# Order of the expert-row gathers: four v then four u, in place of one u and one v

**Profile.** How to read it: one execution, slowest core, us unless ns; L and a number is a source line. 1 busy time by engine, 2 the same in 40 slices (tenths; PEclk the granted TensorE clock), 3 DMA queues, 4 the chain that set the end, 5 groups by cost and what they waited for, 6 DMA issues and landing times.

```text
span 4739.4 us, 28774 instructions
## 1 busy us (share of the span) xinstructions
PE 2416.8 (51%) x9652; PEld 975.1 (21%) x9652; DVE 2263.4 (48%) x4955; ACT 314.7 (7%) x737; POOL 2590.4 (55%) x2429
## 2 busy tenths in 40 slices
PE   7989989989801532533533442343353253233333
PEld 4474436664300100100100110010010010000000
DVE  3215313313797466466457447447546645644400
ACT  1001113321100000000000000000000000000000
POOL 0001200001366777677777777777777767777754
PEclk8958986869855755765665665675675576555577
DMA  3001110014588999999999999999999999999988
GB/s 113 0 9 46 49 50 1 1 63 182 185 325 289 354 354 364 352 370 358 362 350 352 362 359 348 361 353 364 360 347 368 362 348 365 345 382 361 373 312 289
DMA packets 370995, 1290.17 MB, mean 272 GB/s; under 512 B 50328, under 2 KB 51160, under 8 KB 369696
## 3 DMA queue, kind: packets, MB, share of 16 engines
q0 software_dynamic: 331776, 1208.11, 68.7%
q1 hardware_dynamic: 36768, 77.91, 4.5%
q10 hardware_dynamic: 2304, 2.32, 0.2%
HBM read 1267.82 MB, written 20.09 MB: 272 GB/s over the span
## 4 chain that ended last, share of the span: by engine, by line
POOL 29%; issue 25%; PE 8%; DMA 6%; DVE 4%; another core or an unknown queue 4%; ACT 0%; SPq 0%; POOLq 0%; DVEq 0%
POOL mixo L1182 15%; POOL Wreg L1173 14%; DMA mixo<-in_peer_v,Hreg 3%; PE qp L1337 3%; PE yp L1381 3%; DVE Wreg L1452 2%; PE spp L1419 1%; DMA Hreg<-xn_scratch 1%; DMA Wreg<-in_peer_u,Xreg 1%; DMA out_y_prompt<-Hreg 1%; PE yp L1419 1%; DVE Hreg L1571 0%; DVE Xreg L1574 0%; DVE Hreg L1568 0%
## 5 line engine op out<-in xcount | busy, mean ns | idle before, releaser
L1452 DVE SCALAR_TENSOR_TENSOR Wreg<-Wreg,Hreg 128x1024 f32<-128x1024 f32 x1152 | 1410.7, 1225 | 1376.4 <-DMA Wreg<-in_peer_u,Xreg 1318.9
L1381 PE MATMUL yp<-mixo,wz 128*32 128x512 f32 x4608 | 953.5, 973 | 1897.3 <-DMA mixo<-in_peer_v,Hreg 1840.0
L1182 POOL DMA_INDIRECT mixo<-in_peer_v,Hreg x1152 | 1298.0, 1127 | 574.6 <-issue 333.9
L1173 POOL DMA_INDIRECT Wreg<-in_peer_u,Xreg x1152 | 1206.6, 1047 | 393.4 <-issue 340.6
L1381 PEld LDWEIGHTS yp<-mixo,wz 128*32 128x32 f32 x4608 | 164.1, 150 | 2632.2 <-DMA mixo<-in_peer_v,Hreg 2215.7
L322 PE MATMUL z<-Wreg,Hreg 128*128 128x512 f32 x1008 | 442.1, 595 | 1.4 <-PEq L104 1.0
L404 POOL TENSOR_SCALAR small<-small 128x8 f32<-128x8 f32 x27 | 6.2, 229 | 516.6 <-DVE small L473 516.6
L1337 PE MATMUL qp<-Rreg,Hreg 128*128 128x512 f32 x576 | 263.3, 614 | 1.2 <-ACT Hreg L1225 1.2
L322 PEld LDWEIGHTS z<-Wreg,Hreg 128*128 128x128 f32 x1008 | 189.6, 191 | 226.7 <-issue 226.6
L1195 POOL MEMSET wz<- 128x544 f32 x1 | 0.6, 552 | 384.0 <-POOLq L104 384.0
L1337 PEld LDWEIGHTS qp<-Rreg,Hreg 128*128 128x128 f32 x576 | 111.8, 199 | 154.9 <-issue 153.2
(11 more groups left out here) (218 smaller groups left out, 2246.2 us busy)
## 6 DMA issues: line engine op xcount, KB each, us to landing
Wreg<-in_peer_u,Xreg POOLq DMA_INDIRECT x1152
mixo<-in_peer_v,Hreg POOLq DMA_INDIRECT x1152
Wreg<-in_w_in SPq DMA_DIRECT2D x7, 2048.0 KB, 9.3
Rreg<-in_peer_wq SPq DMA_DIRECT2D x8, 1024.0 KB, 20.5
x_scratch<-Hreg SPq DMA_DIRECT2D x9, 512.0 KB, 2.6
xn_scratch<-mixo SPq DMA_DIRECT2D x9, 512.0 KB, 2.8
Hreg<-xn_scratch SPq DMA_DIRECT2D x9, 512.0 KB
Hreg<-x_scratch SPq DMA_DIRECT2D x9, 512.0 KB
```

Of the source, the lines that this page charges most:

```text
L1173: nc.gpsimd.indirect_dma_start(ub[:, n % NU, :], None, u_tab, bass.IndirectOffsetOnAxis(ap=idxU[:, (t % 2) * P + s:(t % 2) * P + s + 1], a ...
L1182: nc.gpsimd.indirect_dma_start(vb[:, n % NV, :], None, v_tab, bass.IndirectOffsetOnAxis(ap=idxV[:, t % 3, s:s + 1], axis=0)).then_inc(v_in ...
L1381: last = nc.tensor.matmul(yp[32 * j:32 * j + 32, 512 * c:512 * c + 512], wz[:, o:o + 32], vb[:, (4 * n + j) % NV, 512 * c:512 * c + 512], ...
L1452: nc.vector.scalar_tensor_tensor(out=ub[:, n % NU, :], in0=ub[:, n % NU, :], scalar=1.0, in1=xcur[t % 2], op0=ALU.mult, op1=ALU.mult, accu ...
```

**Starting point.**

| | before |
|---|---|
| time, median of 3 runs | 4742.62 us (4729.25 to 6508.66) |
| profiled execution's own time | 4741.19 us |
| its span | 4739.4 us |
| PE busy | 2416.8 us (51%) |
| DVE busy | 2263.4 us (48%) |
| ACT busy | 314.7 us (7%) |
| POOL busy | 2590.4 us (55%) |
| queue of the gathers (software dynamic) | 1208.11 MB, packets 68.7% of 16 engines' span |
| u gathers, L1173 | 1152, 1206.6 us busy, 1047 ns each |
| v gathers, L1182 | 1152, 1298.0 us busy, 1127 ns each |
| dots, L1452 | 1152, 1410.7 us busy, 1225 ns each |
| v matmuls, L1381 | 4608, 953.5 us busy, 973 ns each |

**Task.**

```
def peer_tokens(x, wq, keys, u, v):
    ...
    cv, ci = lax.top_k(cand, PEER_TOPK)                     # 8 heads x 16 experts
    e = (jnp.take_along_axis(i1, ci // PEER_TOPK, axis=-1) * N_KEYS
         + jnp.take_along_axis(i2, ci % PEER_TOPK, axis=-1))
    g = jax.nn.softmax(cv, axis=-1)
    ue = u[e]                                               # u, v: 16384 x 1024, float32
    ve = v[e]
    act = jax.nn.gelu(jnp.einsum('nd,nhkd->nhk', x, ue).astype(F32))
    w = (g * act).astype(x.dtype)
    return jnp.einsum('nhk,nhkd->nd', w, ve)
```

**Patch.** POOL issues the same gathers with the same waits, but in groups of four: four v of tile t-1, then four u of tile t. Before, it issued one u, then one v. Buffers, sizes, counts and the other engines' programs stay.

```
                     if t >= 1:
                         pool.wait_ge(iv_done, t)
-                    for s in range(P):
+                    for s in range(0, P, 4):
+                        if t >= 1:
+                            for i in range(4):
+                                gather_v(t - 1, s + i)
                         if t < TILES:
-                            gather_u(t, s)
-                        if t >= 1:
-                            gather_v(t - 1, s)
+                            for i in range(4):
+                                gather_u(t, s + i)
```

**Forecast.** The prediction took the DMA engines to bound the kernel where the change acts, busy 0.96. From 4742 us it took 70 us of POOL waiting won, giving about 4670 us, range 4610 to 4745.

**After the run.** The edit cost 1.4% of the run time.

The kernel with the change took 4801.1 us (median of 7 runs, 4792.54 to 4818.88) against 4740.12 us before: a ratio of 1.0139, 95% interval [1.0117, 1.0161]. It became slower by 1.4%. The profiled execution took 4808.74 us, its span is 4806.9 us.

The account below looks back on a forecast made before the run.

Parts of the forecast that it names:

- The DMA engines bound the kernel, and only POOL's waits starve them: Where u and v run side by side: DMA engines busy 0.96; only the idle 4%, about 130 us, can be won.
- Blocks of four put more gathers between an add and its wait, so that some 100 us of waiting goes and 70 us is won: POOL's waits for v adds: each shrinks by up to 5.4 us, some 100 us removed, 70 us reaching the DMA engines.
- The distance itself: Gathers between a v group's last gather and POOL's wait for its add: eight, about 11 us, become twelve, about 16 us.
- u buffers come free late behind bursts of dots: Tiles' second half: POOL waits for VectorE, some 1 us per block, 130 us, about 4870 us; over 2% slower: 0.05.

**Why the prediction was wrong: the gathers take longer under the dots.**

The forecast was 4670 us, a gain of 70 us; the change cost 61 us (4740.12 to 4801.1 us, ratio 1.0139 [1.0117, 1.0161]).

**The main cause.** A gather on POOL that begins while VectorE runs a dot (a product of two SBUF tiles, 1.22 us) ends 0.81 us behind that dot's end, however early in the dot it began (but for its first 0.04 us), unless its own 0.94 us last longer. Four u tiles landing together make four dots in a burst, and in the second half of a tile a routing step stands between them, so that the dots' pitch, from one start to the next, is often 1.9 to 2.2 us. A gather, 0.30 us and the next gather then fall into step with the dots, each caught early in one: 1.63 or 1.83 us in place of 0.94. In the second halves 181 of 1024 gathers took 1.6 to 1.7 or 1.8 to 1.9 us, 46 before. About as many gathers begin under a dot as before (506 of 1024 against 501), but with 0.60 us of the dot still to run in place of 0.43, and that makes them longer by 235.1 us in place of 148.7. The second half of eight tiles went from 1502.0 to 1577.8 us, the first from 1520.3 to 1524.9. Three tests show it. With the blocks in the first half alone the kernel took 1.0017 of before, with the blocks in the second half alone 1.0162. With each dot replaced by a one-input MAX8 of the same length (1.23 us) no gather was held up by it, and the new order was 24.87 us faster than the old (4679.69 against 4704.56 us). A TENSOR_TENSOR that writes as many columns as the dot, but has one input in PSUM, held up none either (0.94 us with 0.98 us of it to run). And with the dots kept, but the routing steps moved behind every fourth one, the new order took 1.0024 of before, its second half 1501.0 us.

The Trainium skill says in "SBUF — State Buffer", section "Who interferes with whom", that a VectorE instruction with two SBUF inputs contends with a GpSimd instruction that reads SBUF, and one with at most one SBUF input, outside its two-port modes, does not. The traces agree for a gather, which reads its row numbers from a tile in SBUF (Xreg or Hreg in its rows): of the 2048 gathers before, those that began under a dot took up to about 2 us, and in the first half of the tiles, with a MAX8 in its place, the mean was 937 ns. The Trainium skill has, in the section "SBUF: two separate sides" of the same page, whoever starts first block the other for the whole instruction; here that shows one way only, since a dot that began 0.11 us into a gather still took 1.23 us, and that gather 0.94.

**"The DMA engines bound the kernel, and only POOL's waits starve them": the step that failed.** The forecast took the time that POOL is busy with a gather as fixed and gave it no term, so that only waits could cost anything. But before the change the gathers averaged 1.09 us with 0.30 us between them, 1.39 us for each, against 1.36 us of DMA time: POOL was as near to the limit as the DMA engines. The new order made the gathers of the second halves 92 us longer, POOL had only 45 us of waits there to give up, and these halves became 75.8 us longer. The trace of the time before showed that a gather's time is not fixed: gathers of 0.94 us stand in it beside others of 1.6 to 1.9 us. As a reading of the kernel before, the bound was not far off: with MAX8 in place of the dots, POOL spent 270 us less on gathers in the old order, the DMA share stayed at 0.96, and the time fell by 0.35% alone.

**"Blocks of four put more gathers between an add and its wait, so that some 100 us of waiting goes and 70 us is won": not so in the change, and far too large without the dots.** The waits for the v adds in the eight tiles rose, from 161.1 to 213.8 us. In the first half gathers became shorter by 65 us (1092 to 1028 us) and the waits longer by 69: it looks as if POOL came to the same waits earlier, and the half took as long as ever. In the second half waits fell by 16.7 us, which the longer gathers outweighed several times. With no dots to hold the gathers up (a MAX8 in place of each), the waits were 24.6 us fewer in the new order and the time 24.87 us less. That is about what the distance is worth here, a third of the 70 us; the two ratios' intervals leave it some 18 us either way. The distance itself was miscounted too: it was nine gathers, not eight, that became twelve, because the u of the same slot went ahead of the v.

**"u buffers come free late behind bursts of dots": named as the way to the other side, and not it.** POOL's waits for VectorE's dots were 32.0 us before and 27.0 us after. Bursts of dots together with routing in a tile's second half were the right place, but the price was paid in the length of the gathers, which shows as POOL busy and not as a wait.

**Left open.** What sets the end of the first half, where neither shorter gathers nor longer waits moved the time, was not taken apart; the DMA engines moved 360 GB/s there before and 359 after, which fits a limit of theirs and does not show it. That four DMAs in a row on one table cost memory nothing is shown only as far as the new order was the faster one with MAX8, and no slower with the blocks in the first half alone.

**What to carry to other kernels.**

Look at the spread of an instruction's duration, not at its mean alone: a gather of 0.94 us that sometimes takes 1.6 to 1.9 us was held up inside the instruction here, and no list of waits showed it; set it beside the timelines of the other engines. Here an order that batched the transfers batched the work behind them too, so ask in what rhythm the consumer will then run and whether the issuing engine falls into step with it. Where two-input VectorE work has to run beside gathers issued by GpSimd, either dots back to back with the other work behind them (1.28 us pitch, gathers of 0.97 us) or dots spread singly between the gathers did well here; dots at 1.93 us pitch were the bad case.

**What the runs showed of the hardware that was not expected.**

- A gather keeps POOL busy for 0.94 us when VectorE is idle as it begins. When a dot runs, it ends 0.81 us behind that dot. In the five traces with dots this held, within 25 ns, for every one of the 3887 gathers that began more than 0.05 us into a dot with more than 0.15 us of it to run. In the trace before, the twelve that began in the first 0.04 us of a dot took 0.94 us.
- A dot that begins after the gather does, by 0.11 us and often by less, no longer delays it (0.94 us). The exception in the two traces: in the kernel after, six gathers with a dot 4 to 12 ns behind their start took 2.02 to 2.03 us.
- It depends on the instruction and its operands, not on how long VectorE is busy. A MAX8 of 1.23 us, FIND_INDEX8, MATCH_REPLACE8, TENSOR_REDUCE and a TENSOR_TENSOR with one input in PSUM delay nothing. A TENSOR_TENSOR of the routing with two inputs in SBUF, 2.27 us, made one gather 2.87 us long (the run with MAX8 in the old order). One input is not always harmless: a CAST of 256 columns with 0.23 us to run made a gather of the kernel after 1.03 us long, and TENSOR_SCALAR does the like (0.98 us before).
- Taking the dots' delay away from the old order (a MAX8 in place of each dot), 270 us of POOL time, moved the kernel by only 0.35%; the change added 92 us of it in the second halves (1144.5 to 1236.7 us of gathers), where POOL had 45 us of waits left, and paid 76 us of that.
